# One layer step: matmul order in the sample attention, VectorE order in the gated linear attention, key look-up split between VectorE and GpSimd

**Profile.** How to read it: one execution, slowest core, us unless ns; L and a number is a source line. 1 busy time by engine, 2 the same in 40 slices (tenths; PEclk the granted TensorE clock), 3 DMA queues, 4 the chain that set the end, 5 groups by cost and what they waited for, 6 DMA issues and landing times. The chain is left out here.

```text
span 3045.0 us, 38844 instructions
## 1 busy us (share of the span) xinstructions
PE 2653.0 (87%) x12826; PEld 2040.4 (67%) x12826; DVE 1511.7 (50%) x3506; ACT 748.9 (25%) x1333; POOL 153.9 (5%) x147
## 2 busy tenths in 40 slices
PE   6669997776376589889879998999999999999999
PEld 4435554554265246667669997888887888888887
DVE  1334443112653227777877775333334555555554
ACT  1013332111210222212133442222222322222221
POOL 0000000000110000000000000111111000000000
PEclk9879996556555799999889999999999999999999
DMA  4140002220000402212124545666666767666774
GB/s 146 35 146 29 22 0 70 71 70 3 20 0 9 140 9 72 83 57 68 58 84 183 193 187 205 207 207 207 207 207 214 244 241 241 241 240 241 241 241 157
DMA packets 192783, 403.04 MB, mean 132 GB/s; under 512 B 18797, under 2 KB 112957, under 8 KB 183430
## 3 DMA queue, kind: packets, MB, share of 16 engines
q1 hardware_dynamic: 173974, 334.82, 32.5%
q0 software_dynamic: 18736, 67.38, 6.5%
HBM read 329.26 MB, written 76.72 MB: 133 GB/s over the span
## 5 line engine op out<-in xcount | busy, mean ns | idle before, releaser
L1449 PE MATMUL ps<-pu_h_parts,pu_uT_parts 128*128 128x512 f32 x3072 | 742.9, 398 | 0.0
L2035 PE MATMUL ps<-pd_v_parts,pd_w_parts 128*128 128x512 f32 x3072 | 699.0, 390 | 7.1 <-DVE pd_w_parts L2100 7.1
L2035 PEld LDWEIGHTS ps<-pd_v_parts,pd_w_parts 128*128 128x128 f32 x3072 | 578.5, 188 | 127.7 <-DVE pd_w_parts L2100 7.5
L1449 PEld LDWEIGHTS ps<-pu_h_parts,pu_uT_parts 128*128 128x128 f32 x3072 | 576.4, 191 | 115.9
L1472 DVE TENSOR_TENSOR pu_uT_parts<-ps,pu_uT_parts 128x512 fp32r<-128x512 f32 x256 | 165.0, 686 | 430.3 <-ACT pu_uT_parts L1457 427.8
L2096 DVE TENSOR_TENSOR pd_v_parts<-pd_v,pd_v_parts 128x1024 fp32r<-128x1024 f32 x128 | 156.9, 1226 | 296.0 <-ACT pd_v_parts L2062 296.0
L2062 ACT ACTIVATE pd_v_parts<-pd_v 128x1024 fp32r<-128x1024 f32 x128 | 135.6, 1060 | 478.4 <-PE ps L2035 467.5
L1464 ACT ACTIVATE pu_act<-ps 128x512 f32<-128x512 f32 x128 | 76.5, 597 | 568.2 <-PE ps L1449 568.2
L1440 PE MATMUL ps<-ident,pu_u 128*128 128x128 f32 x1024 | 141.8, 284 | 62.0 <-DVE pu_uT_parts L1472 33.9
L1440 PEld LDWEIGHTS ps<-ident,pu_u 128*128 128x128 f32 x1024 | 123.1, 146 | 77.8 <-issue 46.9
L1457 ACT ACTIVATE pu_uT_parts<-ps 128x512 fp32r<-128x512 f32 x256 | 139.6, 598 | 49.6 <-PE ps L1440 49.6
(11 more groups left out here) (377 smaller groups left out, 2875.4 us busy)
## 6 DMA issues: line engine op xcount, KB each, us to landing
pu_u<-in_peer_u SPq DMA_DIRECT2D x128, 512.0 KB, 3.7
pd_v<-in_peer_v SPq DMA_DIRECT2D x64, 1024.0 KB, 7.5
acts<-pu_act SPq DMA_DIRECT2D x128, 256.0 KB, 2.0
gm<-gm_block SPq DMA_DIRECT2D x8, 4096.0 KB, 12.1
pd_act<-acts SPq DMA_DIRECT2D x64, 512.0 KB, 3.6
pd_gates<-gm SPq DMA_DIRECT2D x64, 512.0 KB, 4.9
sa_kv<-in_cache_kv SPq DMA_DIRECT2D x64, 256.0 KB
ps_wq<-in_peer_wq SPq DMA_DIRECT2D x8, 1024.0 KB, 5.3
```

What stands on the lines that cost most here:

```text
L1449: mm = pe.matmul(S.ps[:, 2 + r % 2, :], S.uT[:, r % 2, a, k, :], S.hs[:, b, k, :], start=(k == 0 and a == b), stop=(k == KD - 1 and a == 1))
L2035: mm = pe.matmul(S.ps[:, i, :], ws[:, r, a, t * P:(t + 1) * P], vs[:, r, b, c * 512:(c + 1) * 512], start=(first and a == b), stop=(last a ...
```

**Old kernel.**

| what | before |
|---|---|
| time, median of 3 | 3052.36 us |
| the profiled execution, its span | 3046.95 us, 3045.0 us |
| TensorE matmul busy in the span | 2653.0 us (87%) |
| VectorE busy | 1511.7 us (50%) |
| ScalarE busy | 748.9 us (25%) |
| GpSimd busy | 153.9 us (5%) |
| from 480 to 782 us (sample attention): TensorE busy, granted clock | 215.33 us, 0.57 |
| from 850 to 985 us (gated attention): TensorE busy, VectorE busy, granted clock | 98.41 us, 58.12 us, 0.50 |
| from 1147 to 1480 us (selection): TensorE busy, VectorE busy, granted clock | 304.94 us, 255.08 us, 0.92 |
| L1130 on VectorE: shortest, median, longest of 20 | 282, 288, 4583 ns |
| L1189 on GpSimd: shortest, median, longest of 5 | 4585, 4594, 4601 ns |

**Computes.**

```python
def nsa_global(q, kc_tok, vc_tok, ks_tok, vs_tok, q_pos, ...):
    kc = rmsnorm(compress(kc_tok, cmp_w_pos[0], cmp_proj[0]), kn_cmp_g)
    vc = compress(vc_tok, cmp_w_pos[1], cmp_proj[1])
    logits = jnp.einsum('btghd,bngd->bghtn', qg, kc) * scale + head_bias(rel_bias, d_cmp)
    p_cmp = jax.nn.softmax(jnp.where(mask, logits, NEG), axis=-1) * mask
    o_cmp = jnp.einsum('bghtn,bngd->btghd', p_cmp, vc)
    ...
def gla_scan(q, k, v, log_a, s0):
    def step(S, inp):
        b = jnp.cumsum(ac, axis=2)
        o_inter = jnp.einsum('bhtk,bhkv->bhtv', qc * jnp.exp(b), S)
        attn = jnp.einsum('bhtk,bhsk,bhtsk->bhts', qc, kc, decay)
        o_intra = jnp.einsum('bhts,bhsv->bhtv', attn, vc)
        ...
def peer(h, ...):
    v1, i1 = lax.top_k(s1, PEER_TOPK)
    v2, i2 = lax.top_k(s2, PEER_TOPK)
    cand = (v1[..., :, None] + v2[..., None, :]).reshape(nb, PEER_HEADS, PEER_TOPK * PEER_TOPK)
    score, ci = lax.top_k(cand, PEER_TOPK)
    expert = jnp.take_along_axis(i1, ci // PEER_TOPK, axis=-1) * N_KEYS + jnp.take_along_axis(i2, ci % PEER_TOPK, axis=-1)
```

**Change tried.** Three things are changed. In the sample attention the loops are turned: the matmuls of one part are issued for all four combinations before those of the next part, in the scores in the order 0, 3, 2, 1. In the gated linear attention VectorE's `factors` is split into `exponents` and `scaled` and `mask` into `mask` and `outputs`; the mask of chunk c now stands between the two halves of the factors of chunk c + 1, and the outputs behind both. In the selection VectorE keeps the compare of the look-up; the multiply goes to GpSimd, and the sum over 16 candidates is made there by four halving additions; the two buffers involved are doubled.

```diff
--- before.py
+++ after.py
@@ -756,8 +756,8 @@
 
                         for bb in range(2):
                             for k in range(2):
-                                for g in range(G):
-                                    for n in range(NPAGE):
+                                for n in range(NPAGE):
+                                    for g in range(G):
                                         mm = pe.matmul(cps[g * DK:(g + 1) * DK, bb, k, :, n * NSUB:(n + 1) * NSUB],
                                                        kv[par][:, bb, n, k * P + g * DK:k * P + (g + 1) * DK],
                                                        S.w16[:, k * 2 + g], start=True, stop=True)
@@ -789,16 +789,13 @@
                         pe.wait_ge(m["kcT_ready"], r1)
                         pe.wait_ge(m["copies_ready"], r1)
                         settle(pe, S)
-                        for c, (bb, g) in enumerate(combos):
-                            lhs = q[g * DK:(g + 1) * DK, bb].rearrange("p j t -> p (j t)")
-                            rows = slice(32 * c, 32 * c + 32)
-                            kr = slice(g * DK, (g + 1) * DK)
-                            pe.matmul(csc[rows], lhs, kcT[kr, bb, :], start=True, stop=True)
-                            pe.matmul(S.ps[rows, 0, :], lhs, kT[kr, bb, 0:512], start=True, stop=True)
-                            pe.matmul(S.ps[rows, 1, :], lhs, kT[kr, bb, 512:1024], start=True, stop=True)
-                            pe.matmul(tail[rows], lhs, kT[kr, bb, 1024:K1], start=True, stop=True)
-                            pe.matmul(S.ps[rows, 3, :], lhs, wT[kr, bb, 0:512], start=True, stop=True)
-                            mm = pe.matmul(wtail[rows], lhs, wT[kr, bb, 512:KW], start=True, stop=True)
+                        parts = [(csc, kcT, 0, NC), (S.ps[:, 0, :], kT, 0, 512), (S.ps[:, 1, :], kT, 512, 1024),
+                                 (tail, kT, 1024, K1), (S.ps[:, 3, :], wT, 0, 512), (wtail, wT, 512, KW)]
+                        for dst, keys, lo, hi in parts:
+                            for c in (0, 3, 2, 1):
+                                bb, g = combos[c]
+                                mm = pe.matmul(dst[32 * c:32 * c + 32], q[g * DK:(g + 1) * DK, bb].rearrange("p j t -> p (j t)"),
+                                               keys[g * DK:(g + 1) * DK, bb, lo:hi], start=True, stop=True)
                         mm.then_inc(m["scores_ready"], 1)
                         pe.wait_ge(m["cmp_probs"], r1)
                         pe.matmul(S.ps[:, 6, 0:NC], S.grp[:], lc[:], start=True, stop=True).then_inc(m["group_summed"], 1)
@@ -821,17 +818,20 @@
                             tr.then_inc(m["turn_bank"], 1)
                         pe.wait_ge(m["turn_moved"], (rr * 2 + par) * 4 + 4)
                         settle(pe, S)
-                        for c, (bb, g) in enumerate(combos):
-                            rows = slice(32 * c, 32 * c + 32)
-                            gc = slice(g * DK, (g + 1) * DK)
+                        tiles = [(slice(32 * c, 32 * c + 32), bb, slice(g * DK, (g + 1) * DK)) for c, (bb, g) in enumerate(combos)]
+                        for rows, bb, gc in tiles:
                             pe.matmul(S.ps[rows, 7, 0:DK], pTc[:, rows], vc[:, bb, gc], start=True, stop=True)
-                            for n in range(NPAGE):
-                                pe.matmul(S.ps[rows, 0, 0:DK], pTs[:, n, rows],
-                                          kv[par][:, bb, n, 3 * P + g * DK:3 * P + (g + 1) * DK], start=(n == 0), stop=False)
+                        for n in range(NPAGE):
+                            for rows, bb, gc in tiles:
+                                pe.matmul(S.ps[rows, 0, 0:DK], pTs[:, n, rows], kv[par][:, bb, n, 3 * P + gc.start:3 * P + gc.stop],
+                                          start=(n == 0), stop=False)
+                        for rows, bb, gc in tiles:
                             pe.matmul(S.ps[rows, 0, 0:DK], pTn[:, 0, rows], vn[par][:, bb, 0, gc], start=False, stop=True)
-                            for n in range(4):
-                                pe.matmul(S.ps[rows, 3, 0:DK], pTw[:, n, rows],
-                                          wn[par][:, bb, n, P + g * DK:P + (g + 1) * DK], start=(n == 0), stop=False)
+                        for n in range(4):
+                            for rows, bb, gc in tiles:
+                                pe.matmul(S.ps[rows, 3, 0:DK], pTw[:, n, rows], wn[par][:, bb, n, P + gc.start:P + gc.stop],
+                                          start=(n == 0), stop=False)
+                        for rows, bb, gc in tiles:
                             mm = pe.matmul(S.ps[rows, 3, 0:DK], pTn[:, 1, rows], vn[par][:, bb, 1, gc], start=False, stop=True)
                         mm.then_inc(m["values_ready"], 1)
 
@@ -1106,7 +1106,7 @@
         with nc.Block() as block:
             @block.vector
             def _(dve):
-                def factors(c):
+                def exponents(c):
 
                     p = c % 2
                     b = S.gb[:, :, span[c]]
@@ -1123,6 +1123,9 @@
                     dve.tensor_scalar(dq[:], dq[:], CLAMP, None, ALU.min)
                     dve.tensor_scalar(kt[:, p], kt[:, p], CLAMP, None, ALU.min)
                     dve.drain().then_inc(s_df, 1)
+
+                def scaled(c):
+                    p = c % 2
                     dve.wait_ge(s_ex, c + 1)
                     for h in range(2):
                         r = slice(64 * h, 64 * h + 64)
@@ -1146,6 +1149,8 @@
                                           S.gmask[:, int(c == CH)].rearrange("p (n e) -> p n e", e=GRP), ALU.mult)
                     dve.tensor_copy(keT[:], S.ps[:, 4, 0:256].rearrange("p (a n) -> p a n", a=2))
                     dve.drain().then_inc(s_am, 1)
+
+                def outputs(c):
                     dve.wait_ge(s_o, c + 1)
                     dve.tensor_copy(S.ogla[:, c, :].rearrange("p (a b v) -> p b a v", a=2, b=2),
                                     outs.rearrange("p b (a v) -> p b a v", a=2))
@@ -1154,15 +1159,19 @@
                 dve.memset(qb[:], 0.0)
                 dve.memset(qt[:], 0.0)
                 dve.drain()
-                factors(0)
+                exponents(0)
+                scaled(0)
                 for c in range(CH):
-                    factors(c + 1)
+                    exponents(c + 1)
                     mask(c)
+                    scaled(c + 1)
+                    outputs(c)
                     for a in range(2):
                         dve.scalar_tensor_tensor(st[:, a, :], st[:, a, :], eb[:, c % 2, a, P - 1:P], S.ps[:, 5 + a, 0:DVG],
                                                  ALU.mult, ALU.add)
                     dve.drain().then_inc(s_sv, 1)
                 mask(CH)
+                outputs(CH)
 
                 for a in range(2):
                     if a:
@@ -1488,14 +1497,14 @@
         sc2 = sb(nc, ctx, "ps_scores_rest", [P, NT, 2, NKEY])
         val = sb(nc, ctx, "ps_val", [P, NT, 2, TOPK])
         idx = sb(nc, ctx, "ps_idx", [P, NT, 2, TOPK], U32)
-        idf = sb(nc, ctx, "ps_idf", [P, NT, 2, TOPK])
+        idf = sb(nc, ctx, "ps_idf", [P, 2, NT, 2, TOPK])
         cand = sb(nc, ctx, "ps_cand", [P, NT, TOPK, TOPK])
         cand2 = sb(nc, ctx, "ps_cand_rest", [P, NT, TOPK, TOPK])
         best = sb(nc, ctx, "ps_best", [P, NT, TOPK])
         ci = sb(nc, ctx, "ps_ci", [P, NT, TOPK], U32)
         cab = sb(nc, ctx, "ps_cab", [P, 2, NT, TOPK], U32)
         caf = sb(nc, ctx, "ps_caf", [P, 2, NT, TOPK])
-        hot = sb(nc, ctx, "ps_hot", [P, NT * TOPK, TOPK])
+        hot = sb(nc, ctx, "ps_hot", [P, 2, NT * TOPK, TOPK])
         s_g = nc.alloc_semaphore("ps_gain_loaded")
         s_q = nc.alloc_semaphore("ps_query_summed")
         s_qg = nc.alloc_semaphore("ps_query_scaled")
@@ -1506,6 +1515,8 @@
         s_rt = nc.alloc_semaphore("ps_root_ready")
         s_sc = nc.alloc_semaphore("ps_scores_summed")
         s_sv = nc.alloc_semaphore("ps_scores_moved")
+        s_pk = nc.alloc_semaphore("ps_picks_ready")
+        s_id = nc.alloc_semaphore("ps_ids_looked_up")
         score = S.ps[:, 4:7, :].rearrange("p a (b n) -> p (a b) n", b=2)
         q_sample = S.ps[:, 6, 0:2 * (NTOK - SEQ)].rearrange("p (a n) -> p a n", a=2)
         keys_turned = S.ps[:, 6, P:P + 2 * NKEY].rearrange("p (a n) -> p a n", a=2)
@@ -1630,6 +1641,12 @@
                 head(PH // 2 - 1, 0)
                 head(PH // 2 - 1, 1, more=False)
 
+            @block.gpsimd
+            def _(pool):
+                with pool.Fori(0, PH // 2) as i:
+                    for odd in range(2):
+                        look_up_ids(nc, S, pool, hot, idf, s_pk, s_id, i, odd)
+
             @block.vector
             def _(dve):
                 def query(h):
@@ -1654,7 +1671,7 @@
                     low(S, dve, i * 3, r + 1)
                     top16(dve, [(sc[0:m, t, a], sc2[0:m, t, a], val[0:m, t, a], idx[0:m, t, a])
```

(33 more changed lines are left out.)

**Forecast.** The prediction took the kernel as a chain of stages on one core, each stage's saving reaching the end undiminished. Its terms, 60 + 32 + 30 = 122 us off 3052, gave 2930 us, range 2885 to 2990 us.

**Effect.** The kernel now needs 5.7% less time.

The changed kernel takes 2873.86 us (median of 4 runs, 2870.89 to 2877.23), the kernel before 3050.7 us in the same session (3047.41 to 3053.86): 0.9427 of it, 95% interval 0.9414 to 0.9441.

A forecast was written before the change was run, and what follows sets the result against it.

The forecast's parts named there:

- all three places: The sample attention, the gated linear attention and the key look-up, predicted to save 60, 32 and 30 us.
- the sample attention's: Four rounds of TensorE matmuls at 1.2 GHz: turning the loops makes neighbours of different tiles overlap, saving 60 us.
- the key look-up's: Eight heads where TensorE waits for L1472: two operations go to GpSimd, 25 us plus some low clock, 30 us.
- If two tiles run at once: Sample attention: scores lose about 30 us, values about 25, and the first matmuls of a round perhaps 5.
- 90 us for four at once: Sample attention: the gain if four tiles run at once, against 0 for an order that serialises; 60 was taken.
- The gated linear attention: VectorE's 8.47 us wait for the outputs in each chunk goes: 8 us from each of four intervals, 32 us.
- TensorE bounds the chunk: Gated linear attention: once VectorE's 8 us wait per interval is gone, TensorE limits the chunk.
- moved under the exponents: Gated linear attention: mask before factors lets attention run under the exponents, part of the 32 us.
- The ways to slower: Score matmuls into one bank exclude each other; GpSimd stalls VectorE 10 us a head: 3080 us, slower given 0.03.

**Why the prediction was wrong.**

The prediction was 2930 us with a range of 2885 to 2990; the time is 2873.86 us against 3050.7 us before. The direction and all three places were right. Two of the three terms were too small: the sample attention's (60 us forecast, 104.5 measured) and the key look-up's (30 and 41.7).

**The main cause of the outcome is that four matmuls on four tiles of TensorE run at once.** A combination of sequence and key group uses only 32 columns of the array. Issued one combination after another, its matmuls follow each other; issued part by part for all four, 64 records of the value matmuls take 1.93 us where 16 took 1.91 us, both at a granted clock of 0.50. The stage fell from 284.6 to 180.1 us, 104.5 of the 177.4 us, and with only this order put back the changed kernel took 2971.42 us (one execution). Nor are only weight loads hidden: on one tile two score records of 512 columns stand 1.70 us from the next two (497.71 and 499.41 us) at that clock, so the 24 of a round would fill some 20 us one by one (an estimate), and all four tiles' scores took 5.72 us. The Trainium skill states it too, in "TensorE: Matmul & The Clock Gate", section "Part 3: Packing small matmuls — row/col tiling": matmuls at distinct tile positions run concurrently, and a set lasts about as long as one, with about 4 ns more for each tile. By that rule, the trace agrees: 1.93 us for four against 1.91 us for one.

**The step that failed: "If two tiles run at once, scores lose about 30 us and values about 25; the first matmuls of a round add perhaps 5", and 60 us taken for the stage.** The kernel before shows two matmuls at once only where one combination's last stood beside the next one's first. The prediction counted on two everywhere, named 90 us for four at once, and took the 60 us of two. The measured terms are 48.5 us for the scores, 39.9 for the values, 14.7 for the key sums. With the scores and values interleaved on two tiles instead of four the kernel took 2894.32 us, within the forecast range, and its stage 197.7 us. So four against two is worth some 20 us of the kernel's time, 17.6 us of the stage's. The rest of the stage's miss is size: with pairs it lost 86.9 us, not 60. The key sums, whose two tiles were given 5 us, brought 14. The scores and values in pairs lost 39 and 30 us instead of 30 and 25, and there the granted clock helped: 0.63 to 0.74 in the four rounds' scores where the kernel before had 0.50, and 1.00 in two rounds' values, which took 4.64 us there and 7.89 us at 0.50. At 0.50 throughout, pairs of scores would save an estimated 30 us (four times 16.99 less 9.5), the prediction's own figure.

**The gated linear attention: 32 us were forecast, 31.2 measured** on the traces, and with VectorE's order put back the changed kernel took 30.8 us more. The mask now stands ahead of the second half of the next chunk's factors, so TensorE makes the outputs while VectorE makes that half. TensorE's idle time before its outputs shows it, in the kernel before and then in the one after:

```profile
896.05 0.79 PE L1224 MATMUL ps<-pj,gc_at 128*128 128x128 f32 x2 [9.04 <-DVEq L1148]
```

```profile
747.37 0.79 PE L1233 MATMUL ps<-pj,gc_at 128*128 128x128 f32 x2 [1.33 <-DVEq L1151]
```

These 7.7 us are what the chunk lost (31.79 to 24.08 us), and VectorE's wait of 8.47 us for the outputs fell to 1.99 us. As forecast, TensorE bounds the chunk: it works in 22.67 of its 24.08 us. One part of the reasoning was empty: the attention did not have to be moved under the exponents, as the kernel before already started it right after the last chunk's outputs.

**The key look-up: 30 us were forecast (25 of waiting and some clock), 41.7 measured**, and with the look-up back on VectorE the kernel took 2914.7 us, 40.8 more. The waits came out at about the size given: those of TensorE for VectorE fell from 33.9 + 5.8 to 12.2 us, and the one at the block's end rose from 13.4 to 18.9 us, since GpSimd ends late (at 1358.08 us, 10.4 us after VectorE's last compare): 22.0 us net. The term that was mis-sized is the clock, left at 5 us. Over the stage the granted clock went from 0.90 to 0.94, and nearly the same matmuls took 19.6 us less:

```profile
1112.60:1554.90 442.30, 384.84 (x1748) 283.92 (x1748) 331.13 (x1215) 109.43 (x178) 0.00 (x0) 0.90 0.20 66
```

```profile
977.73:1378.30 400.57, 365.28 (x1746) 271.76 (x1747) 296.20 (x1182) 107.87 (x177) 105.96 (x80) 0.94 0.22 73
```

The first row is the stage in the kernel before, the second in the one after: length, TensorE's busy time, its weight loads, VectorE, ScalarE, GpSimd, clock, DMA. A removed wait paid here almost twice, once as the wait and once in the matmuls behind it, which had run slower until the clock came back. In one head of the kernel before, and then of the one after:

```profile
1192.33 1.97 PE L1440 MATMUL ps<-ident,pu_u 128*128 128x128 f32 x8 [4.92 <-DVE pu_uT_parts L1472]
1193.95 7.48 PE L1449 MATMUL ps<-pu_h_parts,pu_uT_parts 128*128 128x512 f32 x24
```

```profile
1094.96 1.26 PE L1449 MATMUL ps<-ident,pu_u 128*128 128x128 f32 x8 [1.13 <-DVE pu_uT_parts L1481]
1095.97 5.72 PE L1458 MATMUL ps<-pu_h_parts,pu_uT_parts 128*128 128x512 f32 x24
```

Behind the wait of 4.92 us the granted clock was 0.70, behind that of 1.13 us it was 1.00, and the same matmuls took 9.10 and 6.73 us.

The prediction took the gain to come from the weight half being ready 3 us earlier. That is half of the cause. With that half moved ahead of the whole look-up, but the look-up left on VectorE, the kernel took 2920.41 us, no better than with the old look-up: TensorE's wait only moved, 35.9 us now before the next query's matmuls, whose banks VectorE frees after the look-up. An earlier half is not enough: VectorE has to be rid of the multiply and the sum as well. Whether it would have been enough to take these two away and leave the half behind both compares is not shown; no run tried it.

**The ways to slower did not come.** The prediction named two: score matmuls of different tiles that exclude each other in one PSUM bank, and GpSimd's operations holding VectorE back by 10 us a head. (Its sum took 40 us for the second, where eight heads at 10 us make 80.) Score matmuls of different tiles into one bank don't exclude each other: all four write bank 0 together, and the three parts of 512 keys with the short tails take 5.51 us for the four combinations. GpSimd does hold VectorE's second compare (L1693) back. It takes 3.26 us beside GpSimd's multiply instead of 1.49 us, but it stands behind the half that TensorE needs, as forecast:

```profile
1051.43 1.28 DVE L1481 TENSOR_TENSOR pu_uT_parts<-ps,pu_uT_parts 128x512 fp32r<-128x512 f32 x2
1051.59 2.95 POOL L1722 TENSOR_TENSOR ps_hot<-ps_hot,ps_idf 128x1280 f32<-128x1280 f32 x1 [253.48 <-DVE ps_hot L1693]
...
1052.63 3.26 DVE L1693 TENSOR_TENSOR ps_hot<-ps_caf,iota 128x1280 f32<-128x1280 f32 x1
```

L1481, the weight half, with one input in PSUM, runs its usual time beside GpSimd's multiply; L1693, with both inputs in SBUF, starts at 1052.63 us and ends 1.35 us after GpSimd's multiply does (1054.54 us). The Trainium skill, "SBUF — State Buffer", section "Who interferes with whom", says that a VectorE instruction with two SBUF inputs contends with a GpSimd instruction that reads SBUF, and one with at most one does not. By that rule, the trace agrees.

What stays open: the exact share of the clock in the sample attention's gain. It differs from round to round in every kernel, and no run here held it fixed. An estimate comes from the rounds at 0.50 or 0.51. Key sums, scores and values took 11.03, 16.99 and 15.49 us there before, and 7.01, 5.72 and 4.06 us after. Four such rounds lose 107 us, against 103.1 us measured. By this estimate the clock added nothing to the gain, and the order made it.

**What to carry to other kernels.**

Where a matmul fills only some rows or columns of the array, issue the independent ones of all tiles in turn, part by part. With tiles of 32 columns four took the time of one here, so put that into the forecast as a case of its own, and not a half. It does not hold for every shape: the key sums, 16 columns each on two tiles, only fell from 11.03 to 7.01 us. A short overlap at a boundary in the old trace is a sign that more is to be had. Where VectorE stands between TensorE and its next work in two places, look at both before one operation is moved ahead: shortening the engine's work helped here, and reordering it alone did not. When TensorE's waits go, look up the clock behind each of them and count the slow matmuls too.

**What the runs showed of the hardware.**

- Four matmuls of 128 rows by 32 columns run at once at no cost: 16, 32 and 64 records of the value matmuls took 1.91, 1.92 and 1.93 us on one, two and four tiles at 1.2 GHz. The 64-row score tiles do the same, though two of the four share their rows and all four write one bank.
- With two column tiles of 64 the key sums of the first round, 128 records with 16 columns each, fell from 11.03 to 7.01 us at a clock of 0.50 in both. Weight loads were busy in 6.86 of 6.90 us of that stretch.
- The engine starts matmuls of another tile ahead of ones that were issued before them: in the kernel before, the second combination's first two score matmuls (L796, L797) started at 501.25 and 501.46 us, the first combination's last one (L801) only at 502.93 us.
- Matmuls on tiles in turn did not keep the clock down: in the kernel with pairs the values ran at 1.00 in one round and 0.50 in another (4.64 and 7.89 us).
